# Constant loads moved off SyncE's queue, x ahead of weights, sample transposes ahead of values, and a later wait for branch stores

**Profile.** One profiled execution on the slowest core, in us unless ns is written; L12 is line 12 of the kernel. 1 busy time (PEld: TensorE's weight loads), 2 busy tenths in 40 slices (PEclk: granted clock), 3 DMA queues, 4 the chain that ended last, 5 costly groups with the idle time before them and its releaser, 6 DMA issues. The chain is left out here.

```text
span 1934.0 us, 32099 instructions
## 1 busy us (share of the span) xinstructions
PE 1773.3 (92%) x12023; PEld 1566.4 (81%) x12023; DVE 974.9 (50%) x1902; ACT 633.3 (33%) x1361; POOL 458.6 (24%) x438
## 2 busy tenths in 40 slices
PE   5999999799999958888679699999999998999998
PEld 4878788688888734555468499999999998999998
DVE  4746162588888714344345444444444445444443
ACT  3524221466666512333121111111111111444443
POOL 1323131212111142223011011222222110544543
PEclk8999999899999959899689899999999999999999
DMA  4324324133220078998424121111111111221220
GB/s 161 117 98 141 106 79 144 56 96 128 77 77 13 15 245 297 344 352 307 133 87 145 42 56 43 43 43 43 43 43 43 43 43 46 68 76 65 71 76 23
DMA packets 158313, 199.78 MB, mean 103 GB/s; under 512 B 15921, under 2 KB 104130, under 8 KB 158082
## 3 DMA queue, kind: packets, MB, share of 16 engines
q1 hardware_dynamic: 146578, 178.82, 27.9%
q10 hardware_dynamic: 8736, 10.55, 1.6%
q0 software_dynamic: 2896, 9.05, 1.4%
HBM read 163.25 MB, written 39.27 MB: 105 GB/s over the span
## 5 line engine op out<-in xcount | busy, mean ns | idle before, releaser
L2909 PE MATMUL up_bank<-normed_lo,gate_up_hi 128*128 128x384 f32 (+1 forms) x1056 | 346.1, 328 | 7.2 <-DVE gate_up_lo L2951 7.2
L2911 PE MATMUL up_bank<-normed_hi,gate_up_lo 128*128 128x384 f32 (+1 forms) x1056 | 345.8, 327 | 0.0
L2910 PE MATMUL up_bank<-normed_hi,gate_up_hi 128*128 128x384 f32 (+1 forms) x1056 | 345.8, 327 | 0.0
L2909 PEld LDWEIGHTS up_bank<-normed_lo,gate_up_hi 128*128 128x128 f32 x1056 | 198.6, 188 | 7.4 <-DVE gate_up_lo L2951 7.4
L2910 PEld LDWEIGHTS up_bank<-normed_hi,gate_up_hi 128*128 128x128 f32 x1056 | 198.6, 188 | 0.0
L2911 PEld LDWEIGHTS up_bank<-normed_hi,gate_up_lo 128*128 128x128 f32 x1056 | 198.5, 188 | 0.0
L3120 DVE TENSOR_TENSOR normed_lo<-hidden,normed_hi 128x1088 fp32r<-128x1088 f32 x89 | 120.5, 1363 | 147.4 <-ACT normed_hi L3054 147.4
L2945 POOL TENSOR_TENSOR gate_up_lo<-gate_up_raw,gate_up_hi 128x2048 fp32r<-128x2048 f32 x20 | 92.1, 4607 | 380.5 <-ACT gate_up_hi L2918 380.5
L3101 PE MATMUL down_bank<-normed_lo,normed_hi 128*128 128x384 f32 x528 | 174.1, 330 | 8.8 <-POOL normed_lo L3086 8.6
L2923 ACT ACTIVATE silu<-up_bank 128x384 f32<-128x384 f32 (+1 forms) x66 | 31.4, 475 | 450.9 <-PE up_bank L2911 450.9
L3086 POOL TENSOR_TENSOR normed_lo<-down_raw,normed_hi 128x256 fp32r<-128x256 f32 x88 | 130.4, 1484 | 189.7 <-ACT normed_hi L3062 189.7
(11 more groups left out here) (351 smaller groups left out, 3196.2 us busy)
## 6 DMA issues: line engine op xcount, KB each, us to landing
pages<-in_cache_nsa_kv SPq DMA_DIRECT2D x256, 256.0 KB, 4.8
gate_up_raw<-in_w_gate SPq DMA_DIRECT2D x22, 512.0 KB, 4.0
gate_up_raw<-in_w_up SPq DMA_DIRECT2D x22, 512.0 KB, 5.2
down_raw<-in_w_down SPq DMA_DIRECT2D x8, 1408.0 KB, 5.9
w_in_raw<-in_w_in SPq DMA_DIRECT2D x20, 512.0 KB, 6.1
gla_in<-gla_in_rows SPq DMA_DIRECT2D x8, 896.0 KB, 4.6
gla_in_rows<-y SPq DMA_DIRECT2D x24, 256.0 KB, 2.0
x_in<-in_x_prompt SPq DMA_DIRECT2D x8, 512.0 KB, 4.6
```

Source lines behind the costliest of these rows:

```text
L2909: nc.tensor.matmul(out, w_hi, x_lo, start=(k == 0), stop=False)
L2910: nc.tensor.matmul(out, w_hi, x_hi, start=False, stop=False)
L2911: last = nc.tensor.matmul(out, w_lo, x_hi, start=False, stop=(k == KT - 1))
```

**Old kernel.**

| what | before |
|---|---|
| median of 3 runs (lowest to highest) | 1939.78 us (1928.61 to 1942.66) |
| profiled execution: its own time / its span in the trace | 1936.9 us / 1934.0 us |
| TensorE (PE) busy | 1773.3 us, 92% |
| VectorE (DVE) busy | 974.9 us, 50% |
| ScalarE (ACT) busy | 633.3 us, 33% |
| GpSimd (POOL) busy | 458.6 us, 24% |
| DMA of the hardware queues / the software queue | 189.37 MB / 9.05 MB |

**Reference program.**

```python
h = rms_norm(x, ln_mix)
q, kv, gate, gq, gk, gv, gg, ga = jnp.split(h @ w_in, SPLIT_POINTS, axis=-1)
q = rms_norm(q, q_norm); k_n = rms_norm(kv[:, :, 0::2], k_norm[:, None, :])
...
kc = jnp.einsum('bnckd,c->bnkd', kb, w_pos[0])           # cmp_pos_w: compressed keys and values
o_c, p_c = compressed_branch(q, q_pos, full[:, :, 0], full[:, :, 1], cmp_pos_w, slopes)
idx = select_blocks(p_c, q_pos, L)
o_s = selected_branch(q, q_pos, idx, full[:, :, 2], full[:, :, 3], slopes)   # softmax(q k) v
o_nsa = g[:, :, 0] * o_c + g[:, :, 1] * o_s + g[:, :, 2] * o_w
log_a = jax.nn.log_sigmoid(ga @ w_a2 + b_a) / GLA_TAU
...                                                      # gated linear attention, gla_norm
x = x + jnp.concatenate([o_nsa, o_g], axis=-1) @ w_out
h2 = rms_norm(x, ln_ffn)
x = x + (jax.nn.silu(h2 @ w_gate) * (h2 @ w_up)) @ w_down
```

**Patch.** Of the constants, only `ln_mix` stays in SyncE's queue. Five row constants are issued by GpSimd, and eight small pieces of `cmp_pos_w` by ScalarE ahead of its first work. The loads of the second chunk's weights (`load_w(1, 1)` to `load_w(1, 3)`) move into the step loop, each behind a load of x. In the tail of the samples the transposes of group g are issued ahead of the value matmuls of group g - 1. The wait for the branch stores moves from GpSimd at the end of the sample stage to SyncE in the output projection, ahead of the loads of the branches.

```diff
@@ project_stage, SyncE
             sp.dma_start(ln_col[:, :], a["ln_mix"].rearrange("l (k p) -> p (l k)", p=P),
-                         allow_slow_non_contiguous=True).then_inc(consts_landed, 16)
+                         allow_slow_non_contiguous=True).then_inc(ln_landed, 16)
             load_w(0, 1)
             load_x(1)
             load_w(0, 2)
             load_w(0, 3)
             load_x(2)
             load_w(1, 0)
-            sp.dma_start(q_gain[:, :, :], a["q_norm"].rearrange("l (a d) -> l a d", a=1).to_broadcast(
-                [P, HEADS, HD])).then_inc(consts_landed, 16)
-            sp.dma_start(k_gain[:, :, :], a["k_norm"].to_broadcast([P, 3, HD])).then_inc(consts_landed, 16)
-            sp.dma_start(gla_gain[:, :], a["gla_norm"].to_broadcast([P, DV])).then_inc(consts_landed, 16)
-            sp.dma_start(w_a2[:, :], a["w_a2"][0]).then_inc(consts_landed, 16)
-            sp.dma_start(b_a[:, :], a["b_a"]).then_inc(consts_landed, 16)
-            sp.wait_ge(cleared, 1)
-            for which in range(2):
-                for j in range(P // CMP_BLOCK):
-                    sp.dma_start(cmp_w[j * CMP_BLOCK:(j + 1) * CMP_BLOCK, which, j:j + 1],
...
-            for pair in range(1, KT // 2):
-                load_w(1, pair)
             for m, (c, i) in enumerate(STEPS):
                 if c == 0 and 1 <= i and i + 2 < TILES:
                     load_x(i + 2)
+                if c == 0 and 1 <= i < KT // 2:
+                    load_w(1, i)
@@ GpSimd, after its four memsets
+            pool.dma_start(q_gain[:, :, :], ...).then_inc(rows_landed, 16)
+            pool.dma_start(k_gain[:, :, :], ...).then_inc(rows_landed, 16)
+            pool.dma_start(gla_gain[:, :], ...).then_inc(rows_landed, 16)
+            pool.dma_start(w_a2[:, :], a["w_a2"][0]).then_inc(rows_landed, 16)
+            pool.dma_start(b_a[:, :], a["b_a"]).then_inc(rows_landed, 16)
@@ TensorE at step 2, VectorE at step 1
-                    pe.wait_ge(consts_landed, 16 * CONSTS)
+                    pe.wait_ge(consts_landed, 16 * 8)
+                    pe.wait_ge(rows_landed, 16 * 5)
@@ ScalarE
             nc.scalar.preload_act_table_set("natural_log_exp_and_others")
-            act.wait_ge(consts_landed, 16)
+            act.wait_ge(cleared, 1)
+            for which in range(2):
+                for j in range(P // CMP_BLOCK):
+                    act.dma_start(cmp_w[j * CMP_BLOCK:(j + 1) * CMP_BLOCK, which, j:j + 1],
+                                  a["cmp_pos_w"][0, which].rearrange("(c a) -> c a", a=1),
+                                  allow_slow_non_contiguous=True).then_inc(consts_landed, 16)
+            act.wait_ge(ln_landed, 16)
             take_x(0)
@@ samples_stage, GpSimd
             store_branches(PAIRS - 1)
-            pool.wait_ge(branch_stored, 16 * 4 * PAIRS)
@@ samples_stage, TensorE
-                    else:
-                        slc_values(pair, g - 1)
                     tiles = [(4 * g + m) for m in range(4) if 4 * g + m < KEY_TILES]
                     turn_probs(("slc_T", pair, g), slc[pair % 2],
                                [(j * P, P if j < N_PAGES else DEC_SEQ) for j in tiles])
+                    if g:
+                        slc_values(pair, g - 1)
                     if g == SLC_TURNS - 1:
                         slc_values(pair, g)
@@ output_projection, SyncE
             sp.dma_start(gates[:, :], sample_rows[:, GATE0:GQ0]).then_inc(branches_landed, 16)
+            sp.wait_ge(handed.branch_stored, 16 * 4 * PAIRS)
             for b in range(DEC_BATCH):
                 sp.dma_start(branches[b * DEC_SEQ:(b + 1) * DEC_SEQ, :, :]...
```

More of the change, by code:

```diff
@@ L265, in project_stage @@
         consts_landed = sem("consts_landed")
+        ln_landed = sem("ln_mix_landed")
+        rows_landed = sem("const_rows_landed")
         cleared = sem("consts_cleared")
@@ L445, in _ @@
             load_w(1, 0)
-            sp.dma_start(q_gain[:, :, :], a["q_norm"].rearrange("l (a d) -> l a d", a=1).to_broadcast(
-                [P, HEADS, HD])).then_inc(consts_landed, 16)
-            sp.dma_start(k_gain[:, :, :], a["k_norm"].to_broadcast([P, 3, HD])).then_inc(consts_landed, 16)
-            sp.dma_start(gla_gain[:, :], a["gla_norm"].to_broadcast([P, DV])).then_inc(consts_landed, 16)
-            sp.dma_start(w_a2[:, :], a["w_a2"][0]).then_inc(consts_landed, 16)
-            sp.dma_start(b_a[:, :], a["b_a"]).then_inc(consts_landed, 16)
-            sp.wait_ge(cleared, 1)
-            for which in range(2):
-                for j in range(P // CMP_BLOCK):
-                    sp.dma_start(cmp_w[j * CMP_BLOCK:(j + 1) * CMP_BLOCK, which, j:j + 1],
-                                 a["cmp_pos_w"][0, which].rearrange("(c a) -> c a", a=1),
-                                 allow_slow_non_contiguous=True).then_inc(consts_landed, 16)
-            for pair in range(1, KT // 2):
-                load_w(1, pair)
             for m, (c, i) in enumerate(STEPS):
@@ L486, in _ @@
             sp.wait_ge(gained_stored, 16)
-        CONSTS = 14
         @block.gpsimd
@@ L495, in _ @@
             nc.gpsimd.memset(cmp_window[:, :], 0.0).then_inc(cleared, 1)
+            pool.dma_start(q_gain[:, :, :], a["q_norm"].rearrange("l (a d) -> l a d", a=1).to_broadcast(
+                [P, HEADS, HD])).then_inc(rows_landed, 16)
+            pool.dma_start(k_gain[:, :, :], a["k_norm"].to_broadcast([P, 3, HD])).then_inc(rows_landed, 16)
+            pool.dma_start(gla_gain[:, :], a["gla_norm"].to_broadcast([P, DV])).then_inc(rows_landed, 16)
+            pool.dma_start(w_a2[:, :], a["w_a2"][0]).then_inc(rows_landed, 16)
+            pool.dma_start(b_a[:, :], a["b_a"]).then_inc(rows_landed, 16)
             def rstd_of(mean_, out, r, count, step, value):
@@ L876, in _ @@
                 if m == 1:
-                    dve.wait_ge(consts_landed, 16 * CONSTS)
+                    dve.wait_ge(consts_landed, 16 * 8)
+                    dve.wait_ge(rows_landed, 16 * 5)
                     dve.wait_ge(cleared, 2)
@@ L943, in __init__ @@
         self.up_raw_landed = sem("up_raw_landed")
+        self.branch_stored = sem("branch_stored")
         self.down_raw0 = place(nc, "down_raw0", UP_AT, [P, FT // 2, 2 * P])
@@ L1805, in samples_stage @@
         branch_taken = sem("branch_taken")
-        branch_stored = sem("branch_stored")
+        branch_stored = handed.branch_stored
         mix_ready = sem("sample_mix_ready")
```

**Outcome.** Change in run time: -0.4%.

| what | before | after |
|---|---|---|
| median (lowest to highest), 13 runs each | 1930.24 us (1925.23 to 1942.66) | 1924.01 us (1920.96 to 1928.98) |
| ratio after / before, 95% interval | | 0.996 (0.9946 to 0.9974) |
| profiled execution: own time / span | 1936.9 / 1934.0 us | 1924.02 / 1921.3 us |

The change makes the kernel 0.4% faster: 0.004 of 1930 is 7.7 us, with an interval of 5.0 to 10.4 us. With ten more runs, the median of the kernel before is 1930.24 us instead of the 1939.78 us of the first three; the execution that was profiled took 1936.9 us, 6.7 us more than that median, so the spans of the two traces differ by more (12.7 us) than the medians do (6.2 us).

The account below looks back on a forecast made before the run. TensorE was taken to bound the kernel nearly everywhere (92% busy). Gains of 12.4 (start), 6.9 (tail) and 3.0 us (stage's end) sum to 22.3 us, clock gain and contention about cancelling: 1917 us, range 1908 to 1930.

Parts of the forecast that it names:

- the likeliest case: Whole kernel: faster by over 1%, chance 0.60, against 0.36 for within 1% and 0.04 for slower by over 1%.
- the wait for the fourth block of x: Kernel start: TensorE idles 12.35 us for this load behind constants and weights; issued at about 16 us, it lands in time.
- The step that failed: Kernel start: constants on other queues travel beside the first loads of x and w_in, which may cost one to three us.
- the clock's gain: Last pair's tail: closing gaps may raise TensorE's clock earlier, perhaps 1.3 us a turn for a few turns; about cancels contention.
- the 12.4 us counted whole: Kernel start: all of TensorE's wait for the fourth block of x goes, 12.4 us.
- The rival that was named: Kernel start: ScalarE's eight issues stall 2.84 us each, first work about 18 us late, tail gives nothing; about 1943 us.
- The tail's step: Last pair's tail: the next transposes fill nine waits of value matmuls for copies, saving 6.9 us.
- The store's step: Sample stage's end: without the wait for the last stores' landing, about 3 of 3.7 us before ScalarE's next stage go.

**Why the prediction was right in its range and wrong in its size.**

The forecast was a gain of 22.3 us, 1917 us, with faster by over 1% as the likeliest case. The time, 1924.01 us, lies in the range of 1908 to 1930, but the gain is 7.7 us (0.4%), and the likeliest case did not come. That the time lies in the range is partly luck: the median of the kernel before fell from 1939.78 to 1930.24 us with more runs, and the measured gain, taken from 1939.78, would have given about 1932 us, outside it.

- **The main cause of the small gain: the row constants.** q_norm, k_norm and gla_norm are copied to all 128 partitions by loads in which every partition reads the same few hundred bytes. On GpSimd's queue these loads, 0.44 MB with two small ones behind them, took 41.5% of all 16 DMA engines in the first 30 us, and ln_mix, issued at the same 3.2 us as before, landed after 17.1 us. The first projection matmul moved from 12.71 to 26.34 us, which ate the 12.35 us of the wait for the fourth block of x that had been won. With the same loads at the same moment in the same queue, but with an address of its own for each partition, q_gain landed after 6.1 instead of 17.0 us, the queue took 4.9%, and the kernel ran in 1911.2 us, 0.9898 of the kernel before. With memsets in place of all five loads it ran in 1914.15 us. Both leave out the values of the gains, so they show the cause and are no repair. The loads with addresses of their own also read from another tensor; whether it is the repeated reading or the place of the small tensors in memory that makes the reads slow was not tried.
- **The step that failed** is the price of one to three us for the constants travelling beside the first loads, which the prediction set off against the clock's gain in the tail, and with it the 12.4 us counted whole. It measured 13.6 us; near 300 us, by one store of SyncE's, the changed kernel was 2.3 us ahead, not 12.4. With addresses of their own for the row constants the same store came 12.6 us ahead of the kernel before, so the 12.4 were there to be had and the price was the step that was wrong. The DMA view of the kernel before would have warned. Its first 30 us in 40 slices of 0.75 us, the share of the engines in tenths and what they moved:

```profile
DMA  0000789998799999999981000000000000110121
GB/s 0 0 0 0 126 311 336 377 254 52 254 399 421 407 404 396 434 423 404 399 277 27 21 20 18 9 16 10 19 16 10 19 20 27 40 43 28 44 86 31
```

  From 16 us on, with the row constants in the queue and weights behind them, it moves 9 to 44 GB/s in all slices but one, after 400 GB/s just before, and VectorE got the last of the constants at 34.10 us, 24 us after the load of q_gain was issued (start, busy us, engine, instruction, idle time before and what ended it):

```profile
34.10 0.91 DVE L880 TENSOR_SCALAR q_gain<-q_gain 128x64 f32<-128x64 f32 x8 [10.09 <-DMA cmp_w<-in_cmp_pos_w]
```

  This suggests that the loads behind the constants waited for slow reads rather than for issue, and that SyncE's long issue (8.52 us for three weight loads), which the prediction took for the cost, was back-pressure, that is, a queue that takes no more until its earlier loads move. It is read from the trace and was not tried alone in the old order. In the changed order it shows: with the row loads on GpSimd's queue two weight loads took SyncE 5.93 us to issue, without them 1.07 us. The Trainium skill, page "DMA: Bandwidth & Descriptors", section "Rules for kernel authors", says that spreading loads over SP, ACT and GpSimd adds no bandwidth, because all run on the same 16 DMA engines, and only saves issue time. The trace agrees: GpSimd's queue freed SyncE of these issues, and the loads held 41.5% of the same 16 engines there.
- **The rival that was named**, ScalarE's eight small loads stalling so that its first work comes about 18 us late, came out in its look and not in its cause. Their issue took 14.10 us and ScalarE's first work came 12.3 us late, but with those loads left out the start was as late (26.67 us) and the time 1927.19 us; without the row loads, the same eight issues took 4.32 us.
- **The tail's step held.** The next transposes, issued ahead of the value matmuls that wait for the last copy, were to fill nine waits of 6.9 us in all. These waits are gone, and the clock's gain that the prediction allowed for came too: the tail fell from 28.2 to 16.0 us, with TensorE at full speed (2.4 GHz) from 943 us instead of 959. In another execution with the old order the tail took 25.5 us, and in four more with the new order 15.5 to 16.2 us, so the new order is worth about 9.5 to 12.2 us in traces. With the old order put back alone the kernel took 1932.24 us, ratio 1.0 (0.9981 to 1.0019): within that interval of 0.2% (3.7 us) either way, the whole measured gain is the tail's.
- **The store's step was too large.** Moving the wait for the branch stores into the next stage was to save 3 us. The gap from GpSimd's last issue to ScalarE's first work of the next stage shrank from 3.71 to 2.85 us, by 0.86 instead of 3. What fills the other 2.85 us was not tried.
- **The traces differ by 12.7 us and the medians by 6.2.** The profiled execution of the kernel before was 6.7 us above its median; why is not shown. The page part of the sample stage, from its first transposes to the last pair's tail, where the DMA engines are 97 to 98% busy (800 to 900 us), took 257.3 us before and 258.9 after, so it is not that; over the traces of all seven kernels it took between 253.8 and 263.5 us. That swing is larger than the change, so single executions say little here.

**What to carry to other kernels.**

A load that hands one row to all partitions can be far dearer than its bytes say: look at its time to landing and at the queue's share of the engines, not at its issue time, before moving it to another queue, and keep it clear of the first loads that everything waits for. Issuing it later is not enough if its own values are wanted soon: with the row loads issued at 17 us the kernel took 1921.5 us, and TensorE waited 9.65 us for work on the gains instead. A load that stalls at issue may only be showing that the engines are held by something else; the test is to leave out each suspect alone. In a tail in which one engine's copies alternate with TensorE's matmuls, issuing the next transposes ahead of the matmuls that wait for the last copy saves the waits, and here full clock came earlier too.

**What the runs showed of the hardware.**

- Loads in which 128 partitions read the same range of memory held an engine for 0.89 us a packet on average, against 0.105 us for the same number of packets and bytes from addresses of their own in another tensor; time to landing 17.0 against 6.1 us for 256 KB. Issued at 17 us instead of 3 us the load took as long, 18.4 us. Small pieces as such are not it: q_gain's access pattern has pieces of 256 bytes in both, and the queue 224 packets. The Trainium skill, page "DMA: Bandwidth & Descriptors", section "Why small descriptors are slow (HBM only)", puts the bus overhead of a 256-byte descriptor (one piece of a transfer) at 27%. No run here shows that share by itself; the factor of 2.8 in landing time (17.0 / 6.1) stands between loads with equal pieces, so the size of the pieces does not make it.
- With the row loads on SyncE's queue, in the kernel before, the engines show as at rest (0 to 2 tenths from 16 to 30 us), and the last constant was there at 34.10 us, 24 us after the load of q_gain was issued. On GpSimd's queue the same loads show as engines at work (41.5%) and land after 16.6 to 18.6 us. So the busy share alone does not tell such a load; that the reads are what was slow on SyncE's queue too is likely and not shown.
- The cost crosses queues: 4 KB of ln_mix on SyncE's queue took 17.1 us to land beside those loads, 6.0 us beside the loads with addresses of their own, and the eight loads of 0.1 KB on ScalarE's queue took 14.9 and 5.5 us.
- TensorE's tail of transposes and value matmuls ran without pauses at full speed (2.4 GHz) from 943 us on, 16.0 us in all at a mean granted clock of 0.82 (15.5 to 16.2 us in four more traces). With a pause of 0.4 to 0.9 us in every turn full speed came at 959 us in one execution and at 951 us in another, and the tail took 28.2 us, at a mean granted clock of 0.64, and 25.5 us.
